# Contiguous weight halves, a shorter lag of the down-projection, and fewer products of ones at the start

## The diff under test

The diff reorders the host's layout of the first three weight slabs, so that each half is one contiguous block, and splits the own columns of x into two tensors. It cuts warm-ups from 10 to 8, and fills from 1, 1, 6 behind the first halves and 1, 1, 3 behind the second halves to 0, 2, 3 behind the first halves. The first part of x_past is loaded before slab 5 instead of slab 3, the first key slab stands one unit later in the stream, its split too, and inv_count is loaded ahead of gate 6 instead of gate 1. The low part of the own columns comes one unit earlier, the statistics product of part 2 one unit later. The down-projection follows with a lag of 2 up to chunk 12 and then of 3, and three up-projections instead of four have rests.

```diff
-RESTED = FFN_LAG + 1
+FIRST_LAG = 2
+LAG_GROWS_AT = 12
+RESTED = FIRST_LAG + 1
...
-LOAD_BEFORE = (None, 3, 12, 17, 18)
+LOAD_BEFORE = (None, 5, 12, 17, 18)
-STAT_AFTER = (3, 5, 13, 20, 24)
+STAT_AFTER = (3, 5, 14, 20, 24)
-KEY_SPLIT_AFTER = (5, 8, 28, 32)
+KEY_SPLIT_AFTER = (6, 8, 28, 32)
-LOW_AFTER = (4, 5, 10, 17, 21)
+LOW_AFTER = (3, 5, 10, 17, 21)
-WARM_UPS = 10
-FILL_HALF = (1, 1, 6)
-FILL_REST = (1, 1, 3)
+WARM_UPS = 8
+FILL_HALF = (0, 2, 3)
...
+def ffn_order(s):
+    order = []
+    for j in range(s.FC):
+        order.append(("up", j))
+        if j != LAG_GROWS_AT:
+            behind = j - (FIRST_LAG if j < LAG_GROWS_AT else FFN_LAG)
+            order += [("down", behind)] if behind >= 0 else []
+    return order + [("down", j) for j in range(s.FC - FFN_LAG, s.FC)]
...
-            e.dma_start(own_block[:, 0:own_half], x_own_d[:, 0:own_half]).then_inc(x_own_in, 16)
+            def half_of(i, half):
+                return stream_d[i].rearrange("p n -> (p n)").rearrange("(a p n) -> a p n", a=2, p=P)[half]
+            e.dma_start(own_block[:, 0:own_half], x_own_d).then_inc(x_own_in, 16)
             for i in range(HALVED):
-                e.dma_start(first_half, stream_d[i][:, 0:SLAB // 2]).then_inc(first_half_in[i], 16)
-            e.dma_start(own_block[:, own_half:], x_own_d[:, own_half:]).then_inc(x_own_rest_in, 16)
+                e.dma_start(first_half, half_of(i, 0)).then_inc(first_half_in[i], 16)
+            e.dma_start(own_block[:, own_half:], x_own_rest_d).then_inc(x_own_rest_in, 16)
...
-                    e.dma_start(rest, stream_d[i][:, SLAB // 2:SLAB]).then_inc(raw_in[slot_of[name]], 16)
+                    e.dma_start(rest, half_of(i, 1)).then_inc(raw_in[slot_of[name]], 16)
...
                 if name == ("gate", 1):
                     e.dma_start(cols[:, :], params_d).then_inc(params_in, 16)
+                if name == ("gate", 6):
                     e.dma_start(inv_count[:, :, :], inv_count_d).then_inc(inv_count_in, 16)
...
                         own_unit(u, name, slice(KC // 2, KC))
-                        if u < len(FILL_REST):
-                            fill(FILL_REST[u])
...
-            for j in range(FC + FFN_LAG):
-                if j < FC:
+            for kind, j in ffn_order(s):
+                if kind == "up":
                     up_proj(j)
-                if j == 0:
+                if kind == "down":
+                    down_proj(j)
+                if kind == "up" and j == 0:
...
-                if j >= FFN_LAG:
-                    down_proj(j - FFN_LAG)
```

More of the change, by code:

```diff
@@ L161, in use_order @@
     order += [("branch", m) for m in range(s.KC)] + [("out", m) for m in range(s.KC)]
-    for j in range(s.FC + FFN_LAG):
-        if j < s.FC:
-            order += [("up", j), ("up", s.FC + j)]
-        if j >= FFN_LAG:
-            order.append(("down", j - FFN_LAG))
+    for kind, j in ffn_order(s):
+        order += [("up", j), ("up", s.FC + j)] if kind == "up" else [("down", j)]
     return order
@@ L229, in tile_pieces @@
         return pieces
-    x_own_d = nc.dram_tensor("x_own", [P, KC + KC * TC], f32, kind="ExternalInput").ap()
+    x_own_d = nc.dram_tensor("x_own", [P, KC + KC // 2 * TC], f32, kind="ExternalInput").ap()
+    x_own_rest_d = nc.dram_tensor("x_own_rest", [P, KC // 2 * TC], f32, kind="ExternalInput").ap()
     x_past_d = nc.dram_tensor("x_past", [P, KC * OWN], f32, kind="ExternalInput").ap()
@@ L1643 @@
             slabs.append(column_tile(w_in[0], first + i * P))
+    for i in range(HALVED):
+        halves = slabs[i].reshape(P, 2, -1).transpose(1, 0, 2)
+        slabs[i] = np.ascontiguousarray(halves).reshape(slabs[i].shape)
     weights = np.stack(slabs)
@@ L1667 @@
         past = np.concatenate([ordered[:, :, a:b].reshape(P, -1) for a, b in zip(bounds, bounds[1:])], axis=1)
-        own = np.concatenate([norm1_columns, window[:, :, s.OWN:].reshape(P, -1)], axis=1)
-        in_maps.append({"x_own": own, "x_past": np.ascontiguousarray(past),
+        own = window[:, :, s.OWN:].reshape(P, 2, -1)
+        in_maps.append({"x_own": np.concatenate([norm1_columns, own[:, 0]], axis=1),
+                        "x_own_rest": np.ascontiguousarray(own[:, 1]), "x_past": np.ascontiguousarray(past),
                         "weights": weights, "params": params, "inv_count": inv_count,
```

## What the kernel has to compute

```python
hn = rms_norm(h, norm1[i])
proj = hn @ w_in[i]
u_conv, u_pool, q, k, v, gates = jnp.split(proj, splits, axis=-1)
y_a = conv_module(u_conv, ...)
y_b = pool_mixer(u_pool, w_pool_grp[i], pool_scale[i])
att = stick_breaking_attention(q, k, v)
y_c = att @ w_attn_out[i]
mixed = g[:, :, 0] * y_a + g[:, :, 1] * y_b + g[:, :, 2] * y_c
h = h + mixed @ w_o[i]
h = h + gated_conv_mlp(rms_norm(h, norm2[i]), w_up[i], ffn_dw_w[i], ffn_dw_b[i], w_down[i])
...
def gated_conv_mlp(x, w_up, dw_w, dw_b, w_down):
    u = x @ w_up
    u = causal_dwconv(u, dw_w, dw_b)
    gate, val = jnp.split(u, 2, axis=-1)
    return (jax.nn.gelu(gate) * val) @ w_down
```

## The kernel as it stood

| What | Value |
|---|---|
| Median of 3 executions | 350.58 us (350.01 to 371.35) |
| Profiled execution | 351.44 us, span 349.7 us |
| TensorE (PE) busy | 341.5 us, 98% of the span |
| VectorE, ScalarE, GpSimd busy | 51%, 44%, 25% |
| Chain that ended last | PE 95%, DMA 2%, ACT 1% |
| Spans of the eight cores | 347.0 to 349.7 us |
| Weight slab of 512 KB, issue to landing | 8.6 us (median) |
| TensorE idle, waiting for the first raw weights | 1.6 us |

### One profiled run, no edit

How to read it: one execution, slowest core, us unless ns; L and a number is a source line. 1 busy time by engine, 2 the same in 40 slices (tenths; PEclk the granted TensorE clock), 3 DMA queues, 4 the chain that set the end, 5 groups by cost and what they waited for, 6 DMA issues and landing times.

```text
span 349.7 us, 6309 instructions; the slowest of 8 cores (347.0 to 349.7 us)
## 1 busy us (share of the span) xinstructions
PE 341.5 (98%) x2546; PEld 323.9 (93%) x2546; DVE 177.4 (51%) x389; ACT 152.6 (44%) x279; POOL 88.6 (25%) x79
## 2 busy tenths in 40 slices
PE   6999999999999999999999999999999999999994
PEld 6999999999999987888888999999999999999992
DVE  1176889999733423444555541066444344334442
ACT  1155655103224824566645003386544445444534
POOL 3010551403332211200000212154434423443320
PEclk9999999999999999999999999999999999999999
DMA  7999999794443105944302999988999999991001
GB/s 142 314 332 315 342 323 311 209 269 134 122 120 122 60 2 142 340 144 165 112 0 48 245 321 336 358 274 255 300 308 315 324 316 319 321 318 42 2 1 60
DMA packets 20765, 74.16 MB, mean 212 GB/s; under 512 B 2304, under 2 KB 2560, under 8 KB 20352
## 3 DMA queue, kind: packets, MB, share of 16 engines
q1 hardware_dynamic: 20592, 73.50, 67.0%
q10 hardware_dynamic: 144, 0.26, 0.2%
HBM read 73.22 MB, written 0.52 MB: 211 GB/s over the span
## 4 chain that ended last, share of the span: by engine, by line
PE 95%; DMA 2%; ACT 1%; issue 0%; SPq 0%; DVE 0%; ACTq 0%
PE psum L1552 25%; PE psum L1309 18%; PE psum L1276 9%; PE psum L1277 8%; PE psum L1278 8%; PE psum L1526 4%; PE psum L1571 3%; PE psum L1577 3%; PE psum L1573 3%; PE psum L1357 2%; PE psum L1496 2%; PE psum L1453 2%; DMA raw<-weights 2%; PE psum L1436 1%; PE psum L1483 1%; PE psum L1294 1%
## 5 line engine op out<-in xcount | busy, mean ns | idle before, releaser
L1552 PEld LDWEIGHTS psum<-hn_normed,raw 128*128 128x128 f32 x672 | 78.7, 190 | 1.7
L1552 PE MATMUL psum<-hn_normed,raw 128*128 128x130 f32 x672 | 79.2, 275 | 0.0
L630 POOL TENSOR_TENSOR slab_lo<-raw,slab_hi 128x768 fp32r<-128x768 f32 x24 | 43.6, 1817 | 68.0 <-ACT slab_hi L914 68.0
L1309 PE MATMUL psum<-xg,raw 128*128 128x130 f32 (+2 forms) x368 | 47.6, 285 | 1.6 <-DMA raw<-weights 1.6
L1309 PEld LDWEIGHTS psum<-xg,raw 128*128 128x128 f32 x368 | 45.6, 195 | 2.0 <-DMA raw<-weights 1.9
L1238 DVE SCALAR_TENSOR_TENSOR acc<-psum,cols,acc 128x128 f32<-128x128 f32 x48 | 16.8, 351 | 47.5 <-ACT acc L945 47.5
L945 ACT ACTIVATE acc<-psum,cols 128x128 f32<-128x128 f32 x48 | 19.3, 452 | 30.4 <-PE psum L1552 30.2
L1276 PE MATMUL psum<-x_hi,wk_hi 128*128 128x256 f32 (+1 forms) x80 | 25.2, 314 | 0.0
L914 ACT ACTIVATE slab_hi<-raw 128x1024 fp32r<-128x1024 f32 x24 | 24.9, 1042 | 0.0
L1278 PE MATMUL psum<-x_hi,wk_lo 128*128 128x256 f32 (+1 forms) x80 | 24.3, 304 | 0.0
L1277 PE MATMUL psum<-x_lo,wk_hi 128*128 128x256 f32 (+1 forms) x80 | 24.3, 304 | 0.0
(11 more groups left out here) (202 smaller groups left out, 676.9 us busy)
## 6 DMA issues: line engine op xcount, KB each, us to landing
raw<-weights SPq DMA_DIRECT2D x114, 512.0 KB, 8.6
early_raw<-weights SPq DMA_DIRECT2D x13, 512.0 KB, 14.0
x_past<-x_past SPq DMA_DIRECT2D x2, 1024.0 KB, 15.4
raw<-weights SPq DMA_DIRECT2D x6, 256.0 KB, 7.4
x_past<-x_past SPq DMA_DIRECT2D x1, 1088.0 KB, 19.6
final_g<-final_norm SPq DMA_DIRECT2D x1, 512.0 KB, 6.9
x_past<-x_past SPq DMA_DIRECT2D x1, 384.0 KB, 9.4
own_block<-x_own SPq DMA_DIRECT2D x1, 324.0 KB, 3.2
```

The costliest lines, as they stand in the source:

```text
L630: e.tensor_tensor(slab_lo[j % SPLITS][:, part], raw_of(("down", j))[:, :, :].rearrange("p k n -> p (k n)")[:, part], slab_hi[j % SPLITS][: ...
L1309: last = e.matmul(psum[:, unit_bank(u), 0:TC - t0], w[:, k, :], xg[:, k, t0:TC], start=k == 0, stop=k == KC - 1)
L1552: last = e.matmul(psum[:, UP_BANKS[j % 3] + which, 0:T], w[:, k, :], normed[:, k, :], start=k == 0, stop=k == KC - 1)
```

## On the chip

The edit saved 0.68% of the run time.

The changed kernel takes 348.6 us (median of 8 executions, 347.48 to 369.98), the kernel before 350.6 us. The ratio of the executions with an undisturbed clock is 0.9932, 95% interval 0.991 to 0.9953, so the change makes the kernel about 2.4 us faster (350.6 x 0.0068). Three of the eight executions had a lowered TensorE clock on some cores and took 369 to 370 us; the ratio leaves such executions out.

A forecast was written before the change was run, and what follows sets the result against it. The prediction took TensorE, busy 98% of the span, to bound the kernel nearly everywhere. Its sum was 350.6 - 2.0 (fills) - 0.3 (halves) - 0.5 (rests) + 0.6 (waits) = 348.4 us, range 346.8 to 350.2.

The forecast's parts named there:

- Eight fills are 2.0 us: Between the first units, eight fills fewer at 0.25 us each (twelve records, six fills, took 1.50 us) save 2.0 us.
- The contiguous halves give 0.3 us: At the first loads, contiguous weight halves may land a little sooner, saving 0.3 us, a guess with no row behind it.
- Waits cost 0.6 us, at the first key unit above all: At the first key unit and the first slabs, TensorE waits for data that come just in time, costing 0.6 us.
- Six rests are 0.5 us: In the feed-forward stage, the fourth up-projection without its six rests takes 3.78 us instead of 4.25 us, saving 0.5 us.
- The danger named: At the start, the clock rises some 3 us later, slabs and key chain come late; all gain is lost, 351.6 us.
- the two warm-ups as worth nothing: At the start, two warm-ups fewer save nothing: the ten end at 5.74 us, the first weight half comes at 7.37 us.

## Review

### Why the prediction was right in its sum and wrong in its terms

The forecast was 348.4 us with a range of 346.8 to 350.2 us; 348.6 us was measured, and 2.4 us of gain by the ratio against 2.2 us forecast. The main cause of that gain is the supply of the first data, not the removed work, and the largest part of it that the times settle is the contiguous layout of the halves of the first three weight slabs and of the own columns. Put alone into the kernel before, it gave a ratio of 0.998 (0.9969 to 0.9991) and brought the start of the first key unit (the first product on a weight slab of the keys, behind all the first units) from 29.0 to 27.6 us on the median core; taken alone out of the changed kernel, it cost 1.7 us (0.9981 against 0.9932). Between 3 and 12 us the transfers moved 273 GB/s a core instead of 253, and on the poorest core 257 instead of 201. How the layout turns into time is known in part. In the kernel before it shortened the waits ahead of the key unit from 0.8 to 0.4 us a core and the first sixteen product records from 2.8 to 2.4 us a core. Within the changed kernel the waits were 1.2 us a core with either layout, and the first sixteen records took 2.7 us a core instead of 3.5 us. Why these run faster, no run here shows.

- **"Eight fills are 2.0 us": wrong, mis-sized by three times.** The price of one fill, 0.25 us, was a little high: from the first of the twelve records to the next product it is 14.09 - 12.75 = 1.34 us, 0.22 us a fill and 1.8 us for eight. The error is that all of it was counted as path. Removed from the kernel before with two warm-ups and nothing else, they gained nothing (ratio 1.0013; slowest core still at its key unit at 30.60 us), since TensorE stood waiting for slab halves, for slab 3 (the first weight slab that comes in one piece) and for the key's low half instead, 2.2 us a core where it was 0.8 us, and its first products ran slowly, 4.63 us for sixteen records on the slowest core against 2.34 us at full rate. Put back into the changed kernel with the two warm-ups, they cost 0.6 us on the median core: the waits ahead of the key unit are 0.3 us a core with them and 1.2 us without. A filler ahead of data that comes late is worth only what the data leave.
- **"The contiguous halves give 0.3 us": wrong, mis-sized.** They were worth 0.7 us alone and 1.7 us within the changed kernel. The step that failed was to have no row for it: the profile of before already had the hint, a first wait on some cores and none on others (first product at 5.3 to 7.4 us), and 210 to 283 GB/s over the cores between 3 and 12 us. In the three profiled executions with gaps 4 of 24 cores started their first product at 6.8 us or later; in the seven with contiguous halves none of 56 started later than 5.98 us. As the time is that of the slowest core, evenness seems worth more than the mean landing of a half, which moved only from 7.1 to 6.8 us after issue. The DMA: Bandwidth & Descriptors page of the Trainium skill (Latency and other measured facts) reports that copies slow down as the pitch of HBM rows grows in powers of two, from 207 GB/s at 512 KiB to 103 GB/s at 4 MiB, and advises to pad the pitch or to lay tiles out contiguously. The rows of a half here lay 4 KiB apart, and the runs agree in direction, 253 against 273 GB/s, without showing that it is the same effect.
- **"Waits cost 0.6 us, at the first key unit above all": right in kind, wrong in place.** The changed kernel does have short waits for slabs (up to 1.1 us on one core); ahead of the key unit all its waits add up to 1.2 us a core, 0.8 us before, so the forecast of 0.6 us more was near. But they do not stand at the key unit, where the key's preparation holds TensorE up less than it did: in the kernel before, all eight cores started the key unit 1.91 to 1.95 us after the last own unit (one that projects the core's own columns of x), a unit that takes 1.70 us, because the low half of the key's slab had only just ended, 0.14 to 0.15 us ahead. With the new order it is 1.70 to 1.72 us on seven cores (1.84 us on one), and the low half is ready up to 1.28 us ahead. With the old order of loads, of the key's split and of the own columns' low part put back, two cores waited 0.4 and 0.9 us for the low half and the other six 0.7 to 1.8 us for slab 3, which stood behind the first part of x_past; by the profiles the order was worth 0.9 us at the key unit.
- **"Six rests are 0.5 us": right.** From the first key product to the end the median core took 319.1 us before, 319.1 us with the lag and the rests put back alone, and 318.7 us changed. No down-projection waited with the shorter lag: behind the first key product, the only wait that the waits view shows for TensorE is 0.2 us in the attention, the same on all cores of both kernels.
- **The danger named, a TensorE that reaches full rate later for want of warm-ups and fills and gives the gain back: it came on single cores and did not decide the changed kernel.** Sixteen records at full rate take 2.34 us. In the changed kernel the slowest first sixteen took 3.80 us, and that core's key unit still started at 26.75 us, among the earliest, as it had hardly waited. Where data came later or in another layout it cost more: 4.63 us on the slowest core with the warm-ups and fills alone removed, 4.86 and 4.63 us on two cores of the changed kernel with gaps, 4.26 and 4.42 us on two cores with the old order of loads. With ten warm-ups no core's first sixteen passed 3.7 us from start to next start. The sum took the two warm-ups as worth nothing; no run puts them back alone, so their part in this stays open. The granted clock reads 1.00, the level of 2.4 GHz, for these slow records, as it does for those of the kernel before, though they run at about half rate (2.34 us against 4.63 us). Nor is a long wait enough to bring them: in the kernel before, one core took 2.50 us for its first eight, and another core of the same execution, with the same ten warm-ups and a wait as long (1.64 us), took 1.35 us. The TensorE: Matmul & The Clock Gate page of the Trainium skill (What's actually happening) says that the number of slow products at the start varies from run to run of one kernel; the two cores agree with that in kind, being two cores of one run.

The total came out right by luck, because the errors cancelled: the removed work was taken for 1.4 us too much, and the supply of data for 1.7 us too little. For that supply 0.3 us of gain less 0.6 us of waits were forecast, and 2.4 - 0.6 - 0.4 = 1.4 us of gain is what the fills and the rests leave; this is a remainder, not a measurement. The single terms don't add up to 2.4 us either way one takes them, as each part pays more once the others are in; the intervals of the order, the fills and the whole change also overlap, so only the layout's share and the zero of the fills alone are settled by the times, and the rest stands on the rows of one profiled execution each.

### What to carry to other kernels

Before pricing removed filler, look at what arrives next behind it on every core, not only on the slowest: if data land close behind, the filler is worth only the slack, and the load order and layout come first. Look also at how long the first products behind the warm-ups take, on every core: waits alone did not show what the layout was worth here. On a start-up that many cores share, judge a layout by the spread of the cores' first waits and GB/s, for the slowest core sets the time. A short idle called "issue" in front of a unit that waited for a preparation chain is worth comparing with the unit's bare length; here it hid 0.24 us on all eight cores.

### What was not expected of the hardware

Reading the first halves with a 4 KiB row pitch or as one block, and the own columns likewise, leaves the number of packets unchanged (20,765 in both kernels), and still the eight cores' rates between 3 and 12 us went from 201 to 288 GB/s with gaps, or 210 to 283 GB/s before, to 257 to 286 GB/s without. Over the three profiled executions with gaps a core had 201 to 297 GB/s, over the seven with contiguous halves 247 to 286 GB/s. What inside the memory or the transfer engines evens them out, no run here shows. Nor does any show why, with eight warm-ups, sixteen records of the first products took 2.44 us on one core and 4.63 us on another, behind waits of nearly the same length (1.04 us in the changed kernel, 1.05 us in the one with gaps) and at a granted clock that reads 1.00 for both.
